# Two GpSimd products moved ahead of the low halves of two weight tiles

**Trace summary.** How to read it: one execution, slowest core, us unless ns; L and a number is a source line. 1 busy time by engine, 2 the same in 40 slices (tenths; PEclk the granted TensorE clock), 3 DMA queues, 4 the chain that set the end, 5 groups by cost and what they waited for, 6 DMA issues and landing times.

```text
span 1156.4 us, 24137 instructions
## 1 busy us (share of the span) xinstructions
PE 1144.0 (99%) x10058; PEld 1069.6 (92%) x10058; DVE 551.3 (48%) x987; ACT 628.9 (54%) x1005; POOL 912.1 (79%) x702
## 2 busy tenths in 40 slices
PE   9999999999999999999999999999999999999998
PEld 9998999999998999998999999899888989999997
DVE  5542576543652223223743333658965766333333
ACT  6666776447644655444744444689543327444443
POOL 6987667876986999987899999597662026999994
PEclk9999999999999999999999999999999999999999
DMA  7655445654566556655556565655600034665562
GB/s 284 194 170 173 136 131 161 210 155 156 184 220 201 197 183 187 191 187 168 178 183 185 188 190 184 199 176 171 187 2 3 7 109 167 188 192 184 184 186 104
DMA packets 53660, 192.43 MB, mean 166 GB/s; under 512 B 6320, under 2 KB 7216, under 8 KB 53168
## 3 DMA queue, kind: packets, MB, share of 16 engines
q1 hardware_dynamic: 51824, 184.36, 50.7%
q10 hardware_dynamic: 1728, 6.53, 1.6%
HBM read 188.77 MB, written 1.05 MB: 164 GB/s over the span
## 4 chain that ended last, share of the span: by engine, by line
PE 90%; DVE 6%; ACT 2%; issue 1%; POOL 0%; DMA 0%; ACTq 0%; DVEq 0%; POOLq 0%
PE product L601 17%; PE product L603 17%; PE product L602 17%; PE bank L713 7%; PE bank L715 7%; PE bank L714 7%; PE bank L1222 3%; PE product L1296 2%; PE product L1222 1%; PE product L812 1%; PE product L813 1%; PE product L814 1%; PE bank L770 1%; DVE arena L2166 1%; PE bank L1233 1%
## 5 line engine op out<-in xcount | busy, mean ns | idle before, releaser
L552 POOL TENSOR_TENSOR weight_lo<-raw_ring,weight_hi 128x512 fp32r<-128x512 f32 x684 | 890.0, 1332 | 196.3 <-ACT weight_hi L2588 182.6
L2588 ACT ACTIVATE weight_hi<-raw_ring 128x1024 fp32r<-128x1024 f32 x338 | 357.0, 1059 | 370.4 <-DMA raw_ring<-in_ffn_gu 109.3
L601 PE MATMUL product<-operand_B_hi,weight_hi 128*128 128x256 f32 x1104 | 312.3, 283 | 0.2 <-POOL weight_lo L552 0.2
L603 PE MATMUL product<-operand_B_hi,weight_lo 128*128 128x256 f32 x1104 | 311.7, 282 | 0.0
L602 PE MATMUL product<-operand_B_lo,weight_hi 128*128 128x256 f32 x1104 | 311.2, 282 | 0.0
L601 PEld LDWEIGHTS product<-operand_B_hi,weight_hi 128*128 128x128 f32 x1104 | 208.3, 189 | 3.2 <-POOL weight_lo L552 0.4
L602 PEld LDWEIGHTS product<-operand_B_lo,weight_hi 128*128 128x128 f32 x1104 | 208.1, 189 | 3.1
L603 PEld LDWEIGHTS product<-operand_B_hi,weight_lo 128*128 128x128 f32 x1104 | 208.1, 189 | 0.0
L601 PE MATMUL product<-operand_A_hi,weight_hi 128*128 128x256 f32 x712 | 204.6, 287 | 0.1
L603 PE MATMUL product<-operand_A_hi,weight_lo 128*128 128x256 f32 x712 | 201.0, 282 | 0.0
L602 PE MATMUL product<-operand_A_lo,weight_hi 128*128 128x256 f32 x712 | 201.0, 282 | 0.0
(11 more groups left out here) (413 smaller groups left out, 1532.2 us busy)
## 6 DMA issues: line engine op xcount, KB each, us to landing
raw_ring<-in_w_in SPq DMA_DIRECT2D x95, 512.0 KB, 3.6
raw_ring<-in_ffn_gu SPq DMA_DIRECT2D x88, 512.0 KB, 3.5
raw_ring<-in_ffn_down SPq DMA_DIRECT2D x44, 512.0 KB, 3.5
raw_ring<-in_w_mlp_up SPq DMA_DIRECT2D x32, 512.0 KB, 3.5
raw_ring<-in_w_mlp_down SPq DMA_DIRECT2D x32, 512.0 KB, 3.5
raw_ring<-in_w_out SPq DMA_DIRECT2D x14, 512.0 KB, 3.6
raw_ring<-in_w_gmlp_v SPq DMA_DIRECT2D x8, 512.0 KB, 3.5
raw_ring<-in_w_branch_c SPq DMA_DIRECT2D x8, 512.0 KB, 3.5
```

Of the source, the lines that this page charges most:

```text
L552: last = k.nc.gpsimd.tensor_tensor(k.wlo[:, slot, part], k.raw[:, slot, part], k.whi[:, slot, part].bitcast(F32), ALU.subtract)
L601: mm(ps, w_hi, op.hi[:, b, :], start=b == 0, stop=False)
L603: return mm(ps, w_lo, op.hi[:, b, :], start=False, stop=b == blocks - 1)
L2588: k.nc.scalar.activation(k.whi[:, slot, 0:w], k.raw[:, slot, 0:w], ACT.Copy).then_inc(k.s["hi_ready"], 1)
```

**Timings so far.**

| what | value |
|---|---|
| median of 3 runs | 1157.05 us |
| the profiled execution | 1158.22 us, span 1156.4 us |
| granted TensorE clock, mean over the span | 0.998 |
| TensorE, products | 1144.0 us busy (99%) |
| GpSimd | 912.1 us busy (79%) |
| ScalarE | 628.9 us busy (54%) |
| VectorE | 551.3 us busy (48%) |

**Reference program.**

```python
z = _rmsnorm(h, mix_pre_g) @ w_in                 # attention's q, k, v and the RWKV inputs
q, k = _rope(q, cos, sin) * HEAD_DIM ** -0.5, _rope(k, cos, sin)
s = q @ k.T                                       # attention, three dilated windows
o = softmax(s) @ v
# RWKV: per token decay w, rate a, unit key kk, key k_dir; two directions
state = state * w - (state @ kk) * (kk * a) + v * k_dir
y = state @ r
mix = concatenate([y_att, y_rwkv]) @ w_out
```

**Modification.** GpSimd makes the low halves up to the last two tiles of attention's values, then passes the three waits and makes the two products, then makes the low halves of these last two tiles. Nothing else differs; no instruction is added or taken away.

```diff
     before_rwkv = k.segs["out_2"].start
     pool.wait_ge(k.s["op_ready"], KB)
-    low_parts(1, before_rwkv)
+    last_values = before_rwkv - 2
+    low_parts(1, last_values)
 
     pool.wait_ge(k.s["kka"], 1)
     pool.wait_ge(k.s["decay_exp"], 1)
@@
         k.nc.gpsimd.tensor_tensor(b_, chunks(k.ia[:, 4 * d:4 * d + 4, :]), chunks(k.en[:, 4 * d:4 * d + 4, :]),
                                   ALU.mult).then_inc(k.s["cb_made"], 1)
+    low_parts(last_values, before_rwkv)
     pool.wait_ge(k.s["rope_ev"], 3)
```

**Estimate beforehand.** TensorE, busy 99% of the span, bounds the kernel. Scores 4.6 us later (standstill 3.6 plus the clock's fall), less 0.7 for the old fall saved, gave +3.9 us on 1157.05: 1160.9 us, range 1158.6 to 1163.0.

**After the run.** About level: a run takes 0.42% more time than it did.

The changed kernel takes 1161.37 us (median of 6 runs, 1160.27 to 1162.42) beside 1157.04 us for the kernel before (6 runs). The ratio is 1.0042 with a 95% interval of 1.0033 to 1.0052, so 3.8 to 6.0 us were lost. The forecast was 1160.9 us, in a range from 1158.6 to 1163.0.

A forecast was written before the change was run, and what follows sets the result against it.

The forecast's parts named there:

- The wait: GpSimd's queue ahead of the two products: it idles about 2.8 us for the bonus matmuls and starts at 820.15.
- The turns: GpSimd alternates with VectorE's two-operand SBUF work; the values' third tile starts at 830.45, not 825.49, a 4.96 us standstill.
- Rival B: GpSimd keeps the port through its queue, VectorE last: values lose 2.0 us, scores +3.5 us, 1160.6 us; chance 0.09.
- The old wait: TensorE's 1.96 us wait for rotated keys at the first scores is swallowed, not added, leaving scores +3.6 us.
- The clock: Behind the longer standstill, 3.4 us at half clock takes 1.7 us from the values' third tile; 0.98 us is paid.
- What the old fall gave back: At the scores and first chunk products: 0.7 us comes back if the scores now run at full clock.
- ScalarE's high half: Output projection's fifth tile: high half ends at 839.6, barely covered before the first exponential at 839.7; uncovered, a few tenths.
- A: Rival: the clock stays down for twice the stretch behind the standstill: +5.6 us, 1162.7 us; chance 0.11.
- C: Rival: GpSimd and VectorE get out of each other's way from 820.15; not slower, 1156.5 to 1157.3 us; chance 0.10.
- D: Rival: faster by more than 0.2%, the old wait saved and nothing lost at the values; chance 0.03 with anything unforeseen faster.

The follow-up runs named there:

- e1: Changed kernel with VectorE held ahead of its decayed queries until GpSimd's last low half of the values; ratio 1.0035 to the kernel before.
- e8: Changed kernel unaltered, profiled a second time; third tile at +12.28 us, second scores at +30.48 us from the first bonus matmul.
- e2: Changed kernel with 15 spare matmuls in TensorE's standstill ahead of the values' third tile; ratio 1.0030 to the kernel before.
- e7: Kernel before unaltered, profiled a second time; scores at +14.96 us, second scores at +24.91 us from the first bonus matmul.
- e6: Kernel before with products moved later, behind VectorE's last grown keys and last rotated keys; 1154.69 us beside 1156.28, ratio 0.9983.
- e3: Changed kernel with the products ahead of only the last of the values' tiles, not the last two; ratio 1.0003 to the kernel before.
- e4: Kernel before with only the three waits moved ahead of the last two tiles' low halves, products staying behind them; ratio 1.0020.

**Why the prediction was right, point by point.**

*The wait.* Forecast: GpSimd idles about 2.8 us and starts the products 1.96 us behind the first bonus matmul. Measured: 2.87, and 2.06 (818.99).

*The turns.* Forecast for the third tile's start +12.26, for the fourth's halves +15.66; measured +12.30 and +15.71. The order written down from five rows of before held operation by operation, and e1 shows that VectorE's turns make 2.95 of the 4.84 us. One reading behind it was wrong: in the kernel before L2230 did not run beside a busy GpSimd, which had ended its products at 829.08. The conclusion holds all the same: in the changed kernel the same operation (L2232, 830.18) takes its 1.28 us for two beside GpSimd's halves, which run until 832.64. Rival B, VectorE last, is what e1 forces; left alone the engines did not do it.

*The old wait is swallowed.* It is: the scores wait for nothing in the changed kernel.

*The clock.* Here the size was off. The forecast charged 1.7 us to the third tile, of which 0.98 were to be paid. The tile lost 2.05 (4.83 less 2.78); 0.7 lay inside the fourth tile's wait, 1.3 were paid, so the scores came 5.01 us later than in the first profile of before and not 4.6. In e8 they came 5.5 later. e2, which holds the clock up, gives back 0.7 and not 1.3, because there the last half comes 0.5 us later, behind a key rotation.

*What the old fall gave back.* Forecast 0.7. Against the first profile it is 1.35: from scores to second scores 11.32 us there, 9.97 here. The term counted only the later first reduction and one wait of VectorE, while TensorE ran at half clock for 3.4 us there without standing; the forecast charged a stretch of that length with 1.7 us in the third tile and credited it with 0.7 here. But e7 shows that the kernel before also runs without this fall, with 9.95, and then nothing is given back. So the sum is +3.7 at the second scores against the first profile (forecast 3.9) and +5.1 against the second; the timed difference, 3.8 to 6.0, holds most of the stretch between them. The two terms of the clock were both too small and offset each other against the first profile, so that 1160.9 came so near to 1161.37 is in part luck. How often the clock falls at this place in the timed runs of before is not shown; one of two profiles has it. Their granted clocks, means over the span, bear on it: of the 45 executions of before that were timed with e1 to e6, 20 have 0.998, as the first profile has, with a median of 1157.1 us, and 25 have 0.999 or 1.000 (e7 has 1.000), with 1155.4. That would fit a fall in about half of them, but a mean does not say where the clock fell. The changed kernel's executions have 0.995 to 0.998, all seven.

*ScalarE's high half.* Forecast to be covered barely. It was: it ended at 838.92, the second reduction of the scores at 839.00, the first exponential began at 839.04. ScalarE's timeline:

```profile
837.86 1.06 ACT L2590 ACTIVATE weight_hi<-raw_ring 128x1024 fp32r<-128x1024 f32 x1
839.04 0.51 ACT L3090 ACTIVATE arena<-arena,small 128x256 f32<-128x256 f32 x1
```

*Rivals.* A's twofold stretch of half clock did come, but more than a third of it lay inside the standstill, so it cost 2.05 and not 3.4. C needs the six operations at their lone price, some 9.7 us (e1), with VectorE unhindered beside them; in the changed kernel they took 13.7. In e1, where they have that price, PE stands 1.89 us at the third tile, near C's 2.0, but there VectorE was held by the edit. D: nothing was saved.

**What to carry to other kernels.**

Before work is moved forward in an engine's queue, look at what its wait will be released by: here the products could start only 2.06 us behind the first bonus matmul, and GpSimd's idle time ahead of them delayed the urgent halves queued behind. Where two engines take turns, as GpSimd and VectorE's two-operand work do here, sum the turns in the order of their queues. Moving the less urgent engine's work behind the other's chain (e6) paid, while letting either wait for the other (the changed kernel, e1) only chose which of them PE had to wait for.

**What was not expected of the hardware.**

A standstill of the same length brought the clock's fall in one execution and not in another: 1.96 us in the earlier trace rows with it, 1.89 in e1 with it (first row, behind its third tile's start), 1.91 in e7 without, 2.06 in e3 and 2.08 at e1's scores without, and 3.40 in e4 without (second and third row):

```profile
828.60:832.00 3.40, 3.40 (x10) 2.62 (x9) 2.36 (x2) 1.06 (x1) 0.90 (x1) 0.52 0.00 0
```
```profile
829.80:833.20 3.40, 0.02 (x1) 0.02 (x1) 3.40 (x5) 1.74 (x2) 2.77 (x1) 1.00 0.47 167
833.20:837.00 3.80, 3.79 (x56) 3.71 (x56) 3.05 (x11) 1.72 (x7) 0.00 (x0) 1.00 0.01 2
```

With 4.84 and 4.83 us it fell both times, before the standstill was over. So a single profile of the kernel before carries or lacks some 1.4 us at this place, about a third of what the change cost. What decides it is not shown.
